# Cross attention's output product in three rounded passes, and two heads of prompt values side by side

### What is the reference?

```python
def cross_attention(h, mem_k, mem_v, w_cq, g_cq, w_co):
    B, L, _ = h.shape
    q = rmsnorm((h @ w_cq).reshape(B, L, X_HEADS, X_HEAD_DIM), g_cq)
    s = jnp.einsum('blhd,bmhd->bhlm', q, mem_k, preferred_element_type=jnp.float32) * X_HEAD_DIM ** -0.5
    p = jax.nn.softmax(s, axis=-1)
    o = jnp.einsum('bhlm,bmhd->blhd', p.astype(mem_v.dtype), mem_v).reshape(B, L, X_WIDTH)
    return o @ w_co                          # the output product: 320 x 512 by 512 x 1024
...
    # self-attention, prompt values: per head, probabilities (256 x 256, causal) by values (256 x 64)
    return jnp.einsum('bhqk,bkhd->bqhd', p.astype(v.dtype), v)
```

### What does the change do?

The output weights are rounded by ScalarE (two pieces of 128 x 2048) into free parts of `big`, and GpSimd overwrites the raw pieces with the low parts. ScalarE rounds each head's output as it copies it from PSUM, and VectorE subtracts the low part. A prompt tile is then twelve rounded matmuls, in three passes of four heads. For the sample the high and the low part stand side by side in one stationary tile (64 + 64 columns): four matmuls by the high weights with both, four by the low weights with the high part alone; the low part's sums come out in rows 64 to 127, which ScalarE copies to rows 0 to 63 (`cross_out_low`) and VectorE adds. Prompt values now take a pair of heads at once, at the odd head in both layers: each head's 64 channels as its own stationary tile, the outputs in rows 0 to 63 and 64 to 127 of the same columns of a bank, and ScalarE copies them in one instruction in place of two.

```diff
         cross_sample_lo = PT_r[:, 0:KD * NSAMP].rearrange("p (k t) -> p k t", k=KD)
+        co_hi = [big_r[:, o_:o_ + PIECE] for o_ in (10240, 14336)]
+        co_y = [qz_r[:, o_:o_ + XH * SEQ].rearrange("p (c t) -> p c t", c=XH) for o_ in (0, XH * SEQ)]
+        co_sample = rounded("L")[:, 0:XH * 2 * NSAMP].rearrange("p (c h t) -> p c h t", c=XH, h=2)
+        co_low = [S_t[:, 0:HALF], Pr_t[:, 0:HALF]]
+
+        def co_sample_part(hf, low):
...
@@ -753,18 +764,16 @@
                                  probs[:, (qt + kt) * P:(qt + kt + 1) * P], ident)
                 ins.then_inc(full[b], 1)
 
-            def prompt_values(l, hd):
-
-                pe.wait_ge(*taken("pt", l, hd))
-                c = hd // 2
-                if hd % 2 == 0:
-                    prompt_values.b = open_bank("o", l, c)
-                out = bank[prompt_values.b][:, (hd % 2) * SEQ:(hd % 2 + 1) * SEQ]
-                mm(out, v[:, 0, c * P:(c + 1) * P], PT[hd % 2][:, 0:SEQ], start=True, stop=False)
-                ins = mm(out[:, P:SEQ], v[:, 1, c * P:(c + 1) * P], PT[hd % 2][:, SEQ:SEQ + P],
-                         start=False, stop=True)
-                if hd % 2 == 1:
-                    ins.then_inc(full[prompt_values.b], 1)
+            def prompt_values(l, c):
+
+                for z in range(2):
+                    pe.wait_ge(*taken("pt", l, 2 * c + z))
+                b = open_bank("o", l, c)
+                for kt in range(2):
+                    for z in range(2):
+                        ins = mm(bank[b][64 * z:64 * z + 64, kt * P:SEQ], v[:, kt, c * P + 64 * z:c * P + 64 * z + 64],
+                                 PT[z][:, kt * SEQ:SEQ + kt * P], start=kt == 0, stop=kt == 1)
+                ins.then_inc(full[b], 1)
 
             def sample_scores(l, g):
 
@@ -868,14 +877,11 @@
                         prompt_scores(l, hd + 2)
                     prompt_weights(l, hd)
                     cache_transpose(stage, 0, hd)
-                    if l == 0:
-                        prompt_values(l, hd)
-                    elif hd % 2:
-                        prompt_values(l, hd - 1)
-                        prompt_values(l, hd)
-                        if hd == 3:
+                    if hd % 2:
+                        prompt_values(l, hd // 2)
+                        if l == 1 and hd == 3:
                             layernorm_spread()
-                        if hd < 4:
+                        if l == 1 and hd < 4:
                             for later in (hd + 3, hd + 4):
                                 banks.drop("s", 1, later)
                 for hf in range(2):
@@ -983,14 +989,40 @@
                     values(hd)
                 q = qbd[:, 0:1024].rearrange("p (g h r) -> p g h r", g=2, h=XH)
 
+                w_out = [[p_.rearrange("p (k n) -> p k n", k=2) for p_ in (co_hi[q], lo_piece(("co", l), q))]
+                         for q in range(2)]
+
                 def out_tile(t, half):
-                    w = slot(("co", l)).rearrange("p (k n) -> p k n", k=4)
-                    if half == 0:
+                    cols = slice(half * HALF, (half + 1) * HALF)
+                    b = open_bank("wc", l, half, t)
+                    for xa, wa in ((0, 0), (1, 0), (0, 1)):
                         for hd in range(XH):
-                            pe.wait_ge(*taken("co", l, hd))
-                        for i in range(2 if t == 2 else 0):
-                            pe.wait_ge(*taken("cost", l, i))
-                    token_product(("wc", l, half, t), yT_cross, w, 4, t, col0=half * HALF)
+                            if xa == 1:
+                                pe.wait_ge(*taken("co", l, hd))
+                            elif wa == 1:
+                                pe.wait_ge(*lo_ready(("co", l), hd // 2))
+                            else:
+                                pe.wait_ge(*at("w_hi", "co", l, hd // 2))
+                                pe.wait_ge(*at("x_hi", "co", l, hd))
+                            ins = mm(bank[b][:, :], co_y[xa][:, hd, t * P:(t + 1) * P], w_out[hd // 2][wa][:, hd % 2, cols],
+                                     start=(xa, wa, hd) == (0, 0, 0), stop=(wa, hd) == (1, XH - 1))
+                    ins.then_inc(full[b], 1)
+
+                def sample_out_tile(half):
+                    cols = slice(half * HALF, (half + 1) * HALF)
+                    for i in range(2):
+                        pe.wait_ge(*taken("cost", l, i))
+                    b = open_bank("wc", l, half, 2)
+                    for hd in range(XH):
+                        both = co_sample[:, hd, :, :].rearrange("p h t -> p (h t)")
+                        for low_part in ((True, False) if hd == XH - 1 else (False, True)):
+                            if low_part:
+                                ins = mm(bank[b][0:NSAMP, :], co_sample[:, hd, 0, :], w_out[hd // 2][1][:, hd % 2, cols],
+                                         start=False, stop=False)
+                            else:
+                                ins = mm(bank[b][:, :], both, w_out[hd // 2][0][:, hd % 2, cols],
+                                         start=hd == 0, stop=hd == XH - 1)
+                    ins.then_inc(full[b], 1)
 
                 for hf in range(2):
                     for j in range(8):
...
+            def cross_out_weight_lo(l, q):
+
+                pool.wait_ge(*at("w_hi", "co", l, q))
+                tt(lo_piece(("co", l), q), raw_piece(("co", l), q), co_hi[q].bitcast(F32), ALU.subtract) \
+                    .then_inc(*sets("w_lo_pool", "co", l, q))
+
...
@@ -1783,6 +1821,8 @@
                 for t in range(TILES):
                     unit_power(UNIT["cq", l, t])
                 gain_load(3 * l + 2)
+                for q in range(2):
+                    cross_out_weight_lo(l, q)
                 after_group("css", l, 1)
                 norm_power(3 * l + 2)
...
                     copy(cq_hi[q], raw_piece(("cq", l), q)).then_inc(*sets("w_hi", "cq", l, q))
+
+            def cross_out_weight_hi(l):
+
+                s, n = slot_of(("co", l))
+                act.wait_ge(slot_full[s], 16 * n)
+                act.wait_ge(*at("w_lo", "wo_sum", l, 1))
+                for q in range(2):
+                    copy(co_hi[q], raw_piece(("co", l), q)).then_inc(*sets("w_hi", "co", l, q))
+
+            def cross_out_low(l, half):
+
+                b = take("wc", l, half, 2)
+                copy(co_low[half][0:NSAMP], bank[b][NSAMP:2 * NSAMP, :]).then_inc(*sets("x_hi", "co_low", l, half))
...
@@ -2026,8 +2079,7 @@
                 if hd % 2:
                     c = hd // 2
                     b = take("o", l, c)
-                    copy(yT[0:64, 4 + c, 0:SEQ], bank[b][0:64, 0:SEQ])
-                    copy(yT[64:P, 4 + c, 0:SEQ], bank[b][64:P, SEQ:2 * SEQ]).then_inc(free[b], 1)
+                    copy(yT[:, 4 + c, 0:SEQ], bank[b][:, 0:SEQ]).then_inc(free[b], 1)
 
             def ahead(stage, hf, i):
                 if hf == 0:
@@ -2204,6 +2256,8 @@
                     unit_squares(UNIT["cq", l, t])
                     if t:
                         unit_spread(UNIT["cq", l, t - 1])
+                    if t == 1:
+                        cross_out_weight_hi(l)
                 unit_spread(UNIT["cq", l, 2])
 
                 def exps(hd):
...
@@ -2218,8 +2272,7 @@
 
                 def cross_out(hf):
                     b = take("cost", l, hf)
-                    copy(view(yT_cross[:, 0, :], SEQ + 32 * hf, [[T, XH], [8, 4], [1, NS]]),
-                         view(bank[b][:, :], 0, [[P + 8, XH], [32, 4], [1, NS]])).then_inc(free[b], 1)
+                    copy(co_sample_part(hf, 0), co_sample_source(b)).then_inc(*sets("x_hi", "co_sample", l, hf))
 
                 exps(0)
                 keys_out(stage, 0, KEYS_FIRST)
@@ -2230,7 +2283,7 @@
                     copy(PT[hd % 2][:, :], bank[b][:, :]).then_inc(free[b], 1)
                     keys_out(stage, 0, KEYS_BEHIND[hd])
                     b = take("co", l, hd)
-                    copy(yT_cross[:, hd, 0:SEQ], bank[b][:, 0:SEQ]).then_inc(free[b], 1)
+                    copy(co_y[0][:, hd, :], bank[b][:, 0:SEQ]).then_inc(*sets("x_hi", "co", l, hd))
                 for hf in range(2):
                     b = take("css", l, hf)
                     softmax_exp((l, "cs", hf), hf, bank[b][:, 0:NMEM], Pr[hf][:, 0:NMEM]).then_inc(*sets("exp", l, "cs", hf))
...
@@ -2334,7 +2387,9 @@
             ffn_tokens_hi(0)
             act.wait_ge(slot_full[1], 16 * (uses_before(1, n0) + 2))
             copy(gu_high[0][:, 0:PIECE], gu_raw[0][:, 0:PIECE]).then_inc(ffn_whi, 1)
+            cross_out_low(0, 0)
             ffn_tokens_hi(1)
+            cross_out_low(0, 1)
             norm_squares(2, (2,))
             copy(gu_high[0][:, PIECE:], gu_raw[0][:, PIECE:]).then_inc(ffn_whi, 1)
...
@@ -2450,7 +2505,9 @@
             norm_squares(4, (2,))
             cross_tokens_hi(1, 2)
             cross_attention(1)
-            to_hT(5, range(2))
```

(50 more changed lines are left out.)

### What does the profiler show before the change?

How to read it: one execution, slowest core, us unless ns; L and a number is a source line. 1 busy time by engine, 2 the same in 40 slices (tenths; PEclk the granted TensorE clock), 3 DMA queues, 4 the chain that set the end, 5 groups by cost and what they waited for, 6 DMA issues and landing times.

```text
span 1831.5 us, 23971 instructions
## 1 busy us (share of the span) xinstructions
PE 1742.9 (95%) x8917; PEld 1402.6 (77%) x8917; DVE 1306.1 (71%) x1252; ACT 1083.0 (59%) x1096; POOL 174.4 (10%) x159
## 2 busy tenths in 40 slices
PE   7988988999998987988999999999999999999997
PEld 6866564999997964554888888888888888888886
DVE  5363544544439974634988898889888888889897
ACT  5343434232215476533877778787777787877674
POOL 4140110000004930101000000000000000000010
PEclk9999999999999999997999999999999999999999
DMA  9452337544434645154999999999999999999995
GB/s 312 166 185 76 110 127 252 160 139 148 162 114 161 231 144 173 47 196 183 363 385 351 398 379 371 393 366 390 386 367 392 367 388 387 364 396 371 382 389 205
DMA packets 237005, 497.88 MB, mean 272 GB/s; under 512 B 14928, under 2 KB 46816, under 8 KB 236922
## 3 DMA queue, kind: packets, MB, share of 16 engines
q1 hardware_dynamic: 224218, 479.66, 72.5%
q0 software_dynamic: 4224, 13.01, 2.0%
q10 hardware_dynamic: 8496, 4.33, 0.8%
HBM read 480.46 MB, written 17.35 MB: 272 GB/s over the span
## 4 chain that ended last, share of the span: by engine, by line
PE 52%; DVE 2%; DMA 2%; ACT 1%; issue 1%; POOL 0%; DVEq 0%; POOLq 0%
PE bank L1290 47%; DMA big<-in_we_down 1%; PE bank L1368 1%; PE bank L591 1%; PE bank L932 1%; DMA small_ring<-in_we_down 1%; PE bank L1329 0%; DVE big_r L3311 0%; PE bank L1262 0%; PE bank L1316 0%; PE bank L1346 0%; PE bank L688 0%; DVE x L3246 0%; PE bank L581 0%; ACT big_r L1886 0%
## 5 line engine op out<-in xcount | busy, mean ns | idle before, releaser
L1886 ACT ACTIVATE big_r<-small_ring 128x2048 fp32r<-128x2048 f32 x252 | 478.2, 1916 | 123.7 <-DMA small_ring<-in_we_up 45.0
L3311 DVE TENSOR_TENSOR small_ring_r<-small_ring,big_r 128x2048 fp32r<-128x2048 f32 x192 | 437.0, 2288 | 35.8 <-ACT big_r L1886 34.8
L1290 PE MATMUL bank<-big_r,hT_r 128*128 128x512 f32 x1024 | 384.7, 393 | 1.6 <-DVE kM_r L3317 1.6
L1290 PE MATMUL bank<-small_ring_r,hT_r 128*128 128x512 f32 x768 | 301.3, 392 | 0.0
L1290 PE MATMUL bank<-big_r,kM_r 128*128 128x512 f32 x704 | 274.7, 390 | 0.0
L3311 DVE TENSOR_TENSOR big_r<-big,small_ring_r 128x2048 fp32r<-128x2048 f32 x96 | 219.3, 2291 | 41.6 <-ACT small_ring_r L1886 41.5
L1290 PEld LDWEIGHTS bank<-big_r,hT_r 128*128 128x128 f32 x1024 | 192.7, 188 | 41.3 <-issue 1.8
L1886 ACT ACTIVATE small_ring_r<-big 128x2048 fp32r<-128x2048 f32 x96 | 183.3, 1916 | 53.3 <-DMA big<-in_we_up 28.9
L1290 PEld LDWEIGHTS bank<-small_ring_r,hT_r 128*128 128x128 f32 x768 | 144.5, 188 | 30.1
L1290 PEld LDWEIGHTS bank<-big_r,kM_r 128*128 128x128 f32 x704 | 132.8, 189 | 26.7
L1886 ACT ACTIVATE big_r<-big 128x2048 fp32r<-128x2048 f32 x59 | 113.3, 1920 | 41.0 <-DMA big<-in_we_up 13.1
(11 more groups left out here) (444 smaller groups left out, 2991.0 us busy)
## 6 DMA issues: line engine op xcount, KB each, us to landing
small_ring<-in_we_gate SPq DMA_DIRECT2D x80, 1024.0 KB, 6.0
small_ring<-in_we_up SPq DMA_DIRECT2D x64, 1024.0 KB, 5.7
big<-in_we_down SPq DMA_DIRECT2D x64, 1024.0 KB, 5.8
big<-in_we_up SPq DMA_DIRECT2D x48, 1024.0 KB, 6.7
small_ring<-in_we_down SPq DMA_DIRECT2D x48, 1024.0 KB, 5.6
big<-in_we_gate SPq DMA_DIRECT2D x32, 1024.0 KB, 5.5
small_ring<-in_w_gate SPq DMA_DIRECT2D x11, 1024.0 KB, 5.5
small_ring<-in_w_up SPq DMA_DIRECT2D x11, 1024.0 KB, 7.9
```

Source lines behind the costliest of these rows:

```text
L1290: ins = mm(dst, x_hi_lo[xa][kk], wcols, start=(m < 2 or j == 0) and kk == 0 and (xa, wa) == (0, 0), stop=(m < 2 or j == STAGES - 1) and kk ...
L1886: return A(out, in_, ACT.Copy)
L3311: V.tensor_tensor(low[i % PRING], raw[i % PRING], high[i % PRING].bitcast(F32), ALU.subtract) \
```

### How long did it take before?

| | before |
|---|---|
| time, median of 3 runs | 1834.53 us (1833.68 to 1839.14) |
| profiled execution, time / span | 1833.32 us / 1831.5 us |
| TensorE (PE) matmul busy | 1742.9 us, 95% |
| VectorE (DVE) / ScalarE (ACT) / GpSimd (POOL) busy | 71% / 59% / 10% |
| cross attention and sample output, layer 0 / layer 1 | about 230 to 303 us / 767 to 840 us |
| experts | from about 856 us to the end |

### Faster or slower?

The edit cost 0.62% of the run time.

The changed kernel takes 1846.23 us (median; 1843.87 to 1849.55) beside 1835.64 us for the kernel before, run beside it: 1.0062 times as long, 95% interval 1.0049 to 1.0075. It is slower by about 11 us, where 8 us less was forecast. The profiled execution took 1843.96 us with a span of 1841.9 us, 10.4 us longer than before.

The account below looks back on a forecast made before the run. TensorE was taken to set the pace in cross attention's output tiles. Output product 6.9 us plus prompt values 2.6 less added work 1.5 gave 8.0 us off 1834.5: 1826.5 us, range 1821.5 to 1831.0.

Parts of the forecast that it names:

- GpSimd's two subtractions: Low parts of the output weights, 4.8 us each: claimed to end before the first output tile, with no cost counted.
- The rival: Roundings and subtractions delay softmax and key copies 6 us a layer, packing fails: 1839.6 us; slower by over 0.3% given 0.06.
- ScalarE's two roundings: Rounding of the output weights: 3.8 us, claimed to fit in ScalarE's 4.87 us wait for the query product.
- VectorE's four small subtractions: Four a layer, in a chain alternating between engines: claimed to cost about 0.75 us a layer, 1.5 us in all.
- The gain of the output product: Cross attention's output tiles: 5.25 us a layer exposed, less 1.3 and 0.5 us, gives 3.45 us, 6.9 us in all.
- a prompt tile: Output tile on TensorE: twelve rounded matmuls, 3.0 us for 3.65 us, 0.65 us less; three of four exposed.
- a sample tile: Output tile on TensorE: eight rounded matmuls, 2.0 us, 1.65 us less; both exposed in each layer.
- The 1.3 us: Taken back per layer for ScalarE's copy and VectorE's addition of the sample's low part before the last norm.
- The prompt values: Two heads side by side should halve TensorE's 12 us for 16 heads; softmax soon limits, so 2.6 of 6 us counted.

### Why was the prediction wrong?

**The main cause.** The kernel got 11 us slower (1.0062 times, 1.0049 to 1.0075) because GpSimd's two new subtractions (128 x 2048, 4.5 us each) were set right ahead of a VectorE instruction that reads both of its tensors from SBUF, the last scaling of the last query tile. That instruction lasted 9.25 us for 0.68 us in each layer, to the end of GpSimd's second subtraction, and TensorE, which needed the tile next, stood still for 9.5 us for 0.9 us. With the two subtractions done by VectorE itself the kernel took 0.9973 times the time of before (0.9954 to 0.9992), and with GpSimd doing the same two about 13 us later, beside instructions that mostly read PSUM, 0.9973 times as well (0.9955 to 0.9991): some 16 us less than the change as it was. With only one of the two on GpSimd the scaling lasted 4.8 us and the kernel took 1.0023 times as long (1.0002 to 1.0044).

**The step that failed.** The forecast put GpSimd's two subtractions at nothing, since they end before the first output tile needs them. They do end in time, 22 us ahead of it in layer 1, but VectorE's scaling stood until they were over, and that cost some 16 us. The forecast looked at the reader of the result and not at the neighbour. With the two subtractions moved, to VectorE or to a later time, the kernel took about 5 us less than before (0.0027 x 1835.3 us, interval 1.5 to 8.4 us), for 8.0 us forecast.

**It could be read beforehand.** In the trace of the kernel before, layer 1's mixer, GpSimd subtracts weights of the same shape beside VectorE:

```profile
649.34 2.15 DVE L3184 TENSOR_TENSOR big<-big,chan 128x256 f32<-128x256 f32 x1
...
646.61 4.60 POOL L1726 TENSOR_TENSOR small_ring_r<-small_ring,big_r 128x2048 fp32r<-128x2048 f32 x1
```

A VectorE addition of two SBUF tensors, 256 columns wide, takes 2.15 us and ends 0.3 us after GpSimd does, where a product of two SBUF tensors takes 0.69 us for 512 columns with GpSimd idle. This addition runs once, so its own length beside an idle GpSimd isn't shown.

**The rival was named with the wrong mechanism.** It said that roundings and subtractions could hold up softmax and the key copies by 6 us a layer while the packing of two heads gave nothing, and put 1839.6 us on that; 1846.2 us were measured, and the packing did work. ScalarE's two roundings (3.7 us) did fit in its wait for the query product, as forecast; VectorE's four small subtractions did no harm that shows. One single wait made the loss, in the norm of the queries, ahead of softmax.

**Wait and clock.** Of a layer's loss 8.6 us are the wait itself. Then, after 9.5 us without work, TensorE runs at a mean granted clock of 0.51 (layer 0, 255 to 262 us) and 0.60 (layer 1, 799.5 to 806 us), where the same work had 1.00 before, so that most of it ran at the lower level of 1.2 GHz: the way from those transposes to the first output tile takes 21.9 and 21.7 us, for 20.9 and 20.6 us before, and 20.2 and 20.4 us with the subtractions late.

**The gain of the output product.** TensorE's terms were right: a prompt tile takes 0.70 us less (2.83 us from start to next start, for 3.53 us) and a sample tile 1.56 us less (2.09 us for 3.65 us), where 0.65 and 1.65 us had been forecast. In layer 1 the stretch from the first output tile to the router fell by 4.3 us, and 0.4 to 0.8 us of it came back behind the router; 3.45 us had been forecast. In layer 0 only 0.4 us of it were left at the dense block. There VectorE sets the end: it works through the tokens' low parts, a weight subtraction of 2.28 us and now two more additions of 0.7 us before the sample's norm, and TensorE's wait for that norm grew from 4.2 to 7.7 us while its own products ended earlier. The 1.3 us that the forecast took back for the sample's low part were too little for layer 0. The whole change with the subtractions moved is 0.9973 times, the prompt values alone 0.9979 times (0.9963 to 0.9996), so what the output product itself gives is left uncertain, some 1 us by the times, well inside both intervals; the stretches of the traces from the last query transposes on (to the dense block in layer 0, to the experts' gather in layer 1) sum to 5.2 us less than before with the subtractions late on GpSimd (1.1 and 4.1 us), and to 3.0 us less with them on VectorE.

**The prompt values.** Packing works: 0.80 us for two heads where each had held TensorE for 0.75 us. Alone it gave 3.9 us (interval 0.7 to 6.8 us), for 2.6 us forecast. By the traces the gain lies in layer 0, where the heads' stretch took 27.9 us for 32.5 us at about the same granted clock (0.96 and 0.95). In layer 1 the heads wait for VectorE, 7.4 us at once in the trace of before, and the stretch took 27.1 us for 25.7 us with the packing alone, at a lower clock (0.75 for 0.87), so what the packing gives there is not shown.

**What stays open.** Each trace is one execution. Stretches without changed work differ from trace to trace by a few us (361.2 to 363.8 us from the dense block to layer 1's first transposes of probabilities, 124.1 to 129.4 us to the first prompt scores, at different granted clocks), so the sums of stretches match the times only to some us. The sums also come out larger than the times: with the heads of both layers they come to 9.3 us less than before with the subtractions late on GpSimd and to 6.9 us less with them on VectorE, where the times give about 5 us for both. The mean granted clock of the whole execution is 0.982 over the runs of before, and 0.978 and 0.979 over these two. As an estimate, 0.004 of 1830 us is up to 7 us of work at the higher level, enough for the difference; that it is the reason, and why the clock is lower, no run shows.

### What carries over to other kernels?

That a result of GpSimd comes in time doesn't make its work free: look which VectorE instructions run beside it, and keep those that combine two tensors in SBUF, or scale one from SBUF to SBUF, out of its span. Where GpSimd has slack, start it with a semaphore at a stretch in which VectorE reads PSUM: one added wait was worth 16 us here. In a trace, look for an instruction that lasts many times its usual length and ends just behind another engine's: here that was a wait, and the list of waits showed only TensorE's wait behind it.

### What did the runs show of the hardware?

VectorE instructions with both tensors in SBUF stood for as long as GpSimd's SBUF subtraction ran (0.68 us became 4.81 us beside one and 9.25 us beside two); so did a multiplication from SBUF to SBUF by one value a row (0.35 us became 3.02 us). Subtractions and copies with one operand in PSUM, and reductions of PSUM, kept 0.42 and 0.68 us. Not every instruction from SBUF to SBUF was held: a reciprocal of one value a row kept 0.16 us, and in the trace of before a reduction of 1984 columns took 2.22 us in the midst of four subtractions of GpSimd that ran for 18.4 us:

```profile
602.58 2.22 DVE L3164 TENSOR_REDUCE big<-big 128x64 f32<-128x1984 f32 x1
...
598.30 18.39 POOL L1726 TENSOR_TENSOR small_ring_r<-small_ring,big_r 128x2048 fp32r<-128x2048 f32 x4 [5.43 <-ACT big_r L1886]
```

The Trainium skill, SBUF — State Buffer, section "Who interferes with whom", says this as a rule: a VectorE instruction with two SBUF inputs contends with a GpSimd instruction that reads SBUF, whoever issues first keeps the shared pair for the whole instruction, and one with at most one SBUF input doesn't contend outside the two-port modes, which a multiplication by one value a row can enter. By that rule the scaling should wait for a subtraction, and the traces agree (4.81 us beside one); the multiplication that was held for 3.02 us agrees too. What I had not expected is that a waiting VectorE instruction got no turn between two subtractions that stood back to back: it waited for both, 9.25 us for 2 x 4.5 us.

GpSimd took 4.5 us for the subtraction that VectorE does in 2.28 us. Moved to VectorE, the first of a layer fitted into a gap; the second pushed a copy back, and the way from the last query transposes to the first output tile took 21.4 and 21.2 us, for 20.2 and 20.4 us with both late on GpSimd.

Two float32 products with 64 stationary columns each, into rows 0 to 63 and 64 to 127 of a bank, overlapped: eight instructions of two heads in 0.80 us, where four instructions of one head, with 128 stationary columns, had taken 0.75 us.
